# VectorE copies the compressed value product ahead of the ranking's row sums

### Which function is being tuned?

```python
# compressed branch: one key and one value for each block of 64 positions
s = einsum('bqgrd,bngd->bqgrn', q, kvc[:, :, 0]) * scale
p = masked_softmax(s, cmask)
o_cmp = einsum('bqgrn,bngd->bqgrd', p, kvc[:, :, 1])       # the compressed value product
# ranking: the 16 best blocks by the sum of p over the heads of a group
score = where(j <= cur, p.sum(axis=3) + FORCE * forced, NEG)
_, idx = lax.top_k(score, min(N_SEL, nb))
# selected branch: attention over the positions of those blocks
s = einsum('bqgrd,bqgkld->bqgrkl', q, ksv[..., 0, :]) * scale
...
return jnp.stack([o_cmp, o_sel, o_win], axis=2)
```

### Which lines change?

The copy of the compressed value product from bank 7 (`m_copy(4, ...)`, with its wait for `m_full`) moves on VectorE from behind the first `sel_scores` to ahead of the ranking's row sums. Nothing else changes.

```diff
                 v.memset(bmask[:, 0:1], 0.0)
                 v.memset(bmask[:, NBK - 1:NBK], 0.0)
+                m_copy(4, oS[:, 0, bass.ds(i, 1), :].rearrange("p o c -> p (o c)"), ps[:, 7, 0:H * T])
                 link(v.tensor_reduce(bmask[:, 1:1 + MID], gt, AX.X, ALU.add))
                 v.tensor_scalar(bmask[:, 1:1 + MID], bmask[:, 1:1 + MID], float(KEEP), NEG, ALU.is_ge, ALU.mult).then_inc(rank_out, 1)
                 dve.wait_ge(rank_out, i + 1)
                 sel_scores(1)
-                m_copy(4, oS[:, 0, bass.ds(i, 1), :].rearrange("p o c -> p (o c)"), ps[:, 7, 0:H * T])
                 m_copy(5, PTn[0:NS, 1, :], ps[0:NS, 7, 0:P])
```

### Where does the old version spend its time?

The page is one execution under the profiler, slowest core; times in us unless marked ns, Lnnn a source line. Parts: engine busy times, 40 slices in busy tenths (PEclk is TensorE's granted clock), DMA queues, the critical chain, the costliest instruction groups (busy, mean ns, idle before and its releaser), DMA issues.

```text
span 1845.1 us, 41904 instructions
## 1 busy us (share of the span) xinstructions
PE 1748.6 (95%) x14517; PEld 1629.2 (88%) x14517; DVE 861.6 (47%) x1124; ACT 689.4 (37%) x1298; POOL 1150.3 (62%) x990
## 2 busy tenths in 40 slices
PE   5999999999999989999899799999999999999798
PEld 2999999999999988999799688889798887978798
DVE  4324214322423126354468856665657666566500
ACT  3333333333334334444444243323333332433333
POOL 1566666666667756677377566566665656665575
PEclk9999999999999999999899899999999999999899
DMA  8587878878884445656464577767667776766453
GB/s 249 167 258 254 267 261 259 252 262 258 255 270 138 149 145 197 218 171 220 152 194 129 168 233 216 243 190 248 202 210 229 216 242 195 249 201 188 144 163 104
DMA packets 274614, 385.92 MB, mean 209 GB/s; under 512 B 18727, under 2 KB 210620, under 8 KB 273980
## 3 DMA queue, kind: packets, MB, share of 16 engines
q1 hardware_dynamic: 269370, 375.53, 64.7%
q10 hardware_dynamic: 5156, 9.39, 1.4%
HBM read 375.46 MB, written 25.90 MB: 218 GB/s over the span
## 4 chain that ended last, share of the span: by engine, by line
PE 67%; issue 12%; POOL 11%; DVE 8%; ACT 1%; DMA 1%; POOLq 0%; DVEq 0%; SPq 0%; ACTq 0%
PE ps L675 62%; POOL w_lo L610 11%; PE ps L679 5%; DVE big L1328 2%; DVE big L1416 1%; DVE big L1169 0%; DVE big L1418 0%; DVE big L1326 0%; DVE big L1264 0%; DVE big L1422 0%; DVE big L1162 0%; DMA big<-in_x_sample 0%; DVE big L1355 0%; DVE big L1423 0%; DVE big L1360 0%
## 5 line engine op out<-in xcount | busy, mean ns | idle before, releaser
L610 POOL TENSOR_TENSOR w_lo<-wring,w_hi 128x512 fp32r<-128x512 f32 x672 | 915.1, 1367 | 433.5 <-ACT w_hi L1575 367.3
L675 PE MATMUL ps<-hn_hi,w_hi 128*128 128x320 f32 x2960 | 951.3, 321 | 47.9 <-DVE hn_lo L1149 18.6
L675 PE MATMUL ps<-hn_hi,w_lo 128*128 128x320 f32 x2960 | 923.3, 312 | 0.0
L675 PE MATMUL ps<-hn_lo,w_hi 128*128 128x320 f32 x2960 | 923.0, 312 | 0.0
L675 PEld LDWEIGHTS ps<-hn_hi,w_hi 128*128 128x128 f32 x2960 | 563.2, 190 | 81.8 <-issue 54.4
L675 PEld LDWEIGHTS ps<-hn_lo,w_hi 128*128 128x128 f32 x2960 | 563.7, 190 | 1.6 <-issue 0.2
L675 PEld LDWEIGHTS ps<-hn_hi,w_lo 128*128 128x128 f32 x2960 | 562.5, 190 | 0.5
L1575 ACT CAST w_hi<-wring 128x512 fp32r<-128x512 f32 x480 | 295.6, 620 | 543.9 <-PE ps L675 531.3
L616 POOL TENSOR_SCALAR w_hi<-wring 128x512 fp32r<-128x512 f32 x128 | 84.0, 656 | 154.1 <-PE ps L675 95.3
L675 PE MATMUL ps<-big 128*32 128x512 f32 (+7 forms) x1216 | 140.2, 383 | 15.5 <-POOL big L638 10.0
L318 ACT COPY big<-ps 128x512 f32<-128x512 f32 x160 | 86.8, 590 | 180.3 <-PE ps L679 178.9
(11 more groups left out here) (158 smaller groups left out, 1272.6 us busy)
## 6 DMA issues: line engine op xcount, KB each, us to landing
wring<-in_w_in_a SPq DMA_DIRECT2D x128, 512.0 KB, 5.5
big<-in_cache_kv SPq DMA_DIRECT2D x128, 512.0 KB, 5.4
wring<-in_cache_kv SPq DMA_DIRECT2D x192, 256.0 KB, 3.8
wring<-in_w_qz SPq DMA_DIRECT2D x128, 256.0 KB, 4.0
wring<-in_w_kv SPq DMA_DIRECT2D x48, 512.0 KB, 3.6
wring<-in_w_out_a SPq DMA_DIRECT2D x32, 512.0 KB, 3.4
wring<-in_w_qz SPq DMA_DIRECT2D x32, 512.0 KB, 4.1
wring<-in_state_win SPq DMA_DIRECT2D x64, 256.0 KB, 3.9
```

Of the source, the lines that this page charges most:

```text
L610: nc.gpsimd.tensor_tensor(w_lo[:, h], raw, as_f32(w_hi[:, h]), ALU.subtract).then_inc(split_out, 1)
L675: return nc.tensor.matmul(out, lhsT, rhs, start=start, stop=stop, **kw)
```

### How fast was the old version?

| | |
|---|---|
| time, median of 3 runs | 1841.62 us (1840.99 to 1845.45) |
| profiled execution: its own time, its span | 1846.96 us, 1845.1 us |
| TensorE (PE) busy | 1748.6 us, 95% |
| VectorE (DVE) busy | 861.6 us, 47% |
| ScalarE (ACT) busy | 689.4 us, 37% |
| GpSimd (POOL) busy | 1150.3 us, 62% |
| chain that ended last | PE 67%, issue 12%, POOL 11%, DVE 8% |

### Faster or slower?

New time over old: 0.9905, so faster.

With the change the kernel takes 1824.23 us (median of 4 runs, 1821.57 to 1826.41), against 1841.3 us before (median of 4 runs): ratio 0.9905, 95% interval 0.9889 to 0.9921, 17.1 us less. The forecast was 1826 us with a range of 1821 to 1833.

A forecast was written before the change was run, and what follows sets the result against it. TensorE was taken to set the main loop's pace. Wait removed -11.8, new wait +1, clock returned -5 sum to -15.8 us, giving 1826 us, range 1821 to 1833 (1831 us without any clock returned).

The forecast's parts named there:

- The wait goes as a whole: Inside z_part(5), TensorE's wait for bank 7 in 7 of 8 steps disappears: 11.8 us less.
- What the idle time is worth: TensorE's idle time on bank 7 in z_part(5), about 1.7 us in each of 7 steps, counted as 11.8 us.
- A new wait of 1 us at the second selection scores: At scores(2), TensorE waits some 0.15 us a step for bank 6 after later row sums: about 1 us in 7 steps.
- Clock given back, 5 us: Behind the bank 7 wait, four steps at clock 0.79 lose 6.7 us together; most returns, say 5 us.
- The way to the other side, 1848 us: Ranking's 0.8 us delay reaches the selection scores' softmax, TensorE waits there: 6.4 us added, 1848 us; chance of slower 0.03.

The follow-up runs named there:

- the first rearrangement: Kernel before, VectorE's order kept, TensorE's bank 7 wait and transpose moved from z_part(5) to ahead of the last group of scores(2): 1831.67 us, ratio 0.9943.

### Why was the prediction right?

The main cause of the gain: TensorE sets the pace of the main loop, and in 7 of its 8 steps it stood idle for 1.7 us, 11.8 us in all, until VectorE had copied a product out of PSUM bank 7 that had been finished for 3.3 us. The copy stood behind the ranking and the first selection scores in VectorE's program order; moved ahead of them, it ends before TensorE arrives (1152.32 against 1153.68 us in the step read). Shown by undoing each side alone: with VectorE's old order kept and TensorE's wait moved behind later work the kernel took 1823.87 us, as with the change (1824.23 us); with the change kept and a wait of 1.7 us put back at the same place in all 8 steps it took 1842.7 us, as before (1841.3 us).

**The wait goes as a whole: right.** The forecast took 11.8 us off. After, TensorE's waits in the loop hold no entry for the copy.

**What the idle time is worth: a little undersized.** The forecast counted the idle time and no restart. The steps of the profile before that kept the full clock lasted 80.08, 80.15 and 80.56 us, on average 80.26; steps after 78.42. That is 1.84 us a step for a wait of 1.62 us in each of those three, so some 0.2 us a step go to the restart; 1.84 us make 12.9 us in 7 steps, where the forecast counted 11.8.

**A new wait of 1 us at the second selection scores: did not come.** The forecast delayed VectorE's row sums by 0.8 us and left the threshold instruction behind them at the 0.88 us of the step that it read, so that TensorE would wait at its next scores, `scores(2)`. The delay came, 0.70 us: from the end of the additions to the row sums 0.75 us pass after (1151.60 to 1152.35), 0.05 us before (1153.29 to 1153.34). But the threshold took 0.18 us in all eight steps, against 0.28 to 0.88 before, so in this step the delay was won back at once (0.88 - 0.18 = 0.70) and `scores(2)` found its bank free 0.38 us early (1154.38 against 1154.76). In the steps before, the threshold had ended together with a GpSimd instruction, in seven of the eight a subtraction:

```profile
1152.66 0.63 DVE L1419 TENSOR_TENSOR big<-big 128x900 bf16<-128x900 bf16 x1
...
1154.46 0.88 DVE L1423 TENSOR_SCALAR big<-big 128x30 f32<-128x30 f32 x1
```

```profile
1154.02 1.28 POOL L610 TENSOR_TENSOR w_lo<-big,w_hi 128x512 fp32r<-128x512 f32 x1
```

GpSimd ends at 1155.30 and VectorE at 1155.34; the same 0.03 to 0.04 us stand between the two in all eight steps of that profile (1235.31 and 1235.34, 1398.95 and 1398.98 in two others). After, the subtraction is over when the threshold starts (1152.16 to 1153.44 against 1153.48 in the step read), or within 0.06 us of its end. The row sums run beside that subtraction from 1152.35 to 1153.44 and are not held up: 1.09 us, against 1.08 before. The Trainium skill, in "SBUF — State Buffer", section "SBUF: two separate sides", says that VectorE and GpSimd share a pair of ports under an exclusive lock, which a VectorE instruction needs in a two-port mode or with two SBUF inputs, and that the one that comes second is blocked until the other's instruction is over. The ends of the threshold agree with it, and so do the row sums, which have one input; no run here shows in which mode the threshold ran. The gain does not come from the shorter threshold: with TensorE's wait moved instead it took 0.71 to 0.87 us in six of eight steps, and the kernel still 1823.87 us.

**Clock given back, 5 us: near in size, though read from one execution.** The first profile before granted TensorE a mean clock of 0.79 over 8 us behind the wait in four of the seven steps, part of it at 1.2 instead of 2.4 GHz, and the forecast took most of that loss to go with the wait. What such a step costs can be read from two neighbours of the same execution, the first with the lower clock and the second without:

```profile
1298.11 0.29 DVE L1396 TENSOR_TENSOR big<-ps,own 128x128 f32<-128x128 f32 x1 [2.35 <-PE ps L675]
...
1380.03 0.29 DVE L1396 TENSOR_TENSOR big<-ps,own 128x128 f32<-128x128 f32 x1 [2.36 <-PE ps L675]
...
1460.18 0.29 DVE L1396 TENSOR_TENSOR big<-ps,own 128x128 f32<-128x128 f32 x1 [2.35 <-PE ps L675]
```

They last 81.92 and 80.15 us; the three such steps that can be timed last 81.68 us on average, 1.4 us above the 80.26 of the others. But a second profile of the same kernel had one such step, and the kernel with the wait put back had none in its profile, with waits as long. So the lower clock is no fixed price of the wait.

Its mean price can be estimated from the span and the mean granted clock of every run, taking (1 - clock) x span as the time lost. Over 15 runs of the kernel before, that is 30.2 us on average, over the 4 runs with the change 26.0 us: 4.2 us came back. Without the lost time 1811.4 and 1798.1 us are left, 13.3 us apart, close to the 12.9 us of idle time and restart by the steps. The two, 4.2 and 13.3 us, make up the 17.5 us between the means of these runs. The 4.2 us are rough, since single runs of the kernel before lose between 24 and 35 us, but the loss rises with the wait over the other kernels too: 26.4 us with TensorE's wait moved, 26.0 us with 0.2 us of wait left, 27.4 and 27.9 us with 0.7 to 0.8 us, 28.3 us with 1.7 us put back. That the forecast came so near was partly luck: the profile that it read had a mean clock of 0.981, at the low end of 0.981 to 0.987 in the 15 runs. The Trainium skill, in "TensorE: Matmul & The Clock Gate", section "Part 1: The HAM clock gate", says of the start of a kernel that the number of matmuls run at the lower clock varies between runs of the same kernel. Here the lower clock stands behind a wait in the middle of one, and its number of stretches varies too, four in one profile and one in the other.

**The way to the other side, 1848 us, in which the delay of the ranking runs on to the softmax and TensorE waits there: did not come.** No later wait for VectorE appeared in the loop, since the delay of 0.70 us was made up by the shorter threshold, and 0.38 us of slack were left at `scores(2)`.

So the result, 1824 us against a forecast of 1826, rests on a mechanism that was right and on small errors that partly cancel: 1 us of new wait that did not come and some 1.5 us more for the idle time with its restart on one side, about 1 us too much for the clock on the other.

### What carries over to other kernels?

When the engine that sets the pace hands results through one PSUM bank, look where the copy that frees the bank stands in the other engine's program order: if the result has been ready for microseconds, the wait is made by what stands ahead of the copy, and moving the copy or moving the pace-setter's wait behind other work gains the same (1824.23 and 1823.87 us here). Price the delay that the move causes by the slack of the next thing that needs the delayed result; here it was 0.38 us after the change. A drop of the clock behind a wait is not to be counted per wait from one profile: compare the mean granted clock of many runs with and without the wait (30.2 against 26.0 us lost here).

### What did the runs show of the hardware?

Idle times of 1.7 us that recur once in some 80 us of otherwise dense matmuls were followed by a lower granted clock in four of seven steps in one execution, in one of seven in another, and in none of eight in a third. Behind the same place none followed in the profiles in which this wait was gone or at most 0.8 us. The kernel before took 1836.05 to 1846.69 us in 15 runs; less (1 - clock) x span of each run, 1809.3 to 1814.1 us are left, so most of the spread between its runs goes with the granted clock. A VectorE instruction on 128x30 elements took 0.18 us clear of GpSimd and up to 0.88 us beside a GpSimd subtraction, at whose end it ended. A wait inside a packed group of matmuls shows as TensorE being busy: in the first rearrangement `scores(2)` read 1.98 us of busy time instead of 1.06, and only the weight loads' idle time (0.79 us) named the copy.
